# Attention with the exponentials stationary and [V, ones] moving, a bias table cut to reachable queries, and the spatial product dealt between gate products

## The edit

The units now go head by head, prompt queries and then image queries, each 512 wide. The exponentials (keys x 128 queries) are the stationary operand, and V of that key tile with a column of ones beside it is the moving one, 129 columns; output and row sum come out with queries in the partitions. Each pair of query tiles shares a PSUM bank that is first cleared by a product with zeros. VectorE inverts 4 columns of sums and scales 4 tiles of 128, and a transposing product of 4 tiles brings the output back to channels by tokens, which VectorE copies to its place. TensorE runs two steps behind the scores in place of one, with 4 places of exponentials in place of 3. The tokens of the image are reordered so that each local key tile has a contiguous range of query tiles that can see it: 3, 4, 4, 4, 2 and 1 of the 4, and scores, bias and exponentials are made for those alone. The bias table shrinks likewise (6 x 512 to 2304 columns), has four places in place of two, and its first tables load among the q, k, v slabs. The spatial product's 8 steps are placed one after each of the 8 gate products of the first gate slab, and w_pa's first slab gets another place.

```diff
+LOCAL_Q = [(0, 3), (0, 4), (0, 4), (0, 4), (2, 4), (3, 4)]
+NBIAS = sum(b - a for a, b in LOCAL_Q) * 128
+VW = 130
...
-        pt = [bf(108 * KB + i * KB, 512) for i in range(3)]
-        rc = [f32(112 * KB + i * 2 * KB, 512) for i in range(2)]
+        pt = [bf(at, 512) for at in (108 * KB, 109 * KB, 128 * KB + 512, 129 * KB + 512)]
+        on = [bf(at, 512) for at in (130 * KB + 512, 114 * KB + 512)]
+        rc = [f32(115 * KB + 512 + i * 16, 4) for i in range(2)]
         kcT = bf(116 * KB, NH * 512).rearrange("p (h t) -> p h t", t=512)
-        VC = bf(124 * KB, 4096).rearrange("p (t f) -> p t f", f=1024)
+        zeros = bf(203 * KB + 256, 258)
+        VC = bf(195 * KB, 4 * NH * VW).rearrange("p (t h d) -> p t h d", h=NH, d=VW)
...
+            if c0 == 2560:
+                slab_bias(2)
             QKV_ADA[c0] = [next(later)]
             slab_ada(*QKV_ADA[c0][0])
+            if c0 in (1536, 2048):
+                slab_bias((c0 - 1536) // 512)
         QKV_ADA[2560].append(next(later))
         slab_ada(*QKV_ADA[2560][1])
-        def slab_bias(h):
-            slab(("bias", h), (biasT_d[h], 0, 6, 512))
-
-        for h in range(2):
-            slab_bias(h)
+        slab_bias(3)
...
+        slab_bias(4, 5)
...
-                at = (66, 194)[key[1] % 2]
-                put(key, at, f"bias{key[1] % 2}", at)
+                at = (124, 66, 70.5, 110)[key[1] % 4]
+                put(key, at, f"bias{key[1] % 4}", at)
+            elif key == ("wpa", 0):
+                put(key, 108, "wpa0", "m108")
...
-        UNITS = []
-        for s_ in range(2):
-            for h in range(NH):
-                kts = [(kTP[:, h, s_ * 256 + kt * 128:s_ * 256 + (kt + 1) * 128],
-                        VP[:, s_ * 2 + kt, h * 128:(h + 1) * 128], None) for kt in range(2)]
-                UNITS.append((h, s_ * 256, 256, kts))
+        UNITS, STEPS = [], []
         for h in range(NH):
-            kts = [(kTS[:, h, j * 128:(j + 1) * 128], VS[:, j, h * 128:(h + 1) * 128], j) for j in range(6)]
-            kts += [(kcT[:, h, j * 128:(j + 1) * 128], VC[:, j, h * 128:(h + 1) * 128], None) for j in range(4)]
-            UNITS.append((h, 512, 512, kts))
+            for kind in range(2):
+                u = len(UNITS)
+                UNITS.append((h, kind * 512))
+                if kind == 0:
+                    for s_ in range(2):
+                        STEPS.append((u, "prompt", s_, 2 * s_, 2))
+                else:
+                    for j in range(4):
+                        STEPS.append((u, "cached", j, 0, 4))
+                    for j, (lo, hi) in enumerate(LOCAL_Q):
+                        STEPS.append((u, "local", j, lo, hi - lo))
...
+                    for t in range(4):
+                        G.dma_start(out=VC[:, t, :, 0:128], in_=cv_d[t * 128:(t + 1) * 128, :].rearrange("p (h d) -> p h d", d=128)).then_inc(
+                            *tick("vc", "in", t, n=16))
+                    mark("vc", "in")
+                    pool.wait_ge("pe", "xT", 2, 7)
+                    G.memset(zeros, 0.0)
+                    G.memset(VC[:, :, :, 128:129], 1.0)
+                    G.memset(VX[:, :, :, 128:129], 1.0).then_inc(*tick("pool", "ones"))
...
+            def scores(n):
+                u, kind, j, lo, nq = STEPS[n]
+                h, q0 = UNITS[u]
+                ps = bank(n % 3, "act", "exp", n)
+                if kind == "prompt":
+                    for kt in range(2):
+                        mm = T.matmul(ps[:, kt * 256:(kt + 1) * 256], lhsT=kTP[:, h, j * 256 + kt * 128:j * 256 + (kt + 1) * 128],
+                                      rhs=qT[:, h, j * 256:(j + 1) * 256], start=True, stop=True)
+                elif kind == "cached":
+                    mm = T.matmul(ps[:, 0:512], lhsT=kcT[:, h, j * 128:(j + 1) * 128], rhs=qT[:, h, 512:1024], start=True, stop=True)
+                else:
+                    w = nq * 128
                     bias, = slab_in_use(("bias", h))
-                behind = None
-                for i, (ka, va, ba) in enumerate(kts):
-                    n_ = nth[0]
-                    nth[0] += 1
-                    ps = bank(n_ % 3, "act", "exp", n_)
-                    mm = T.matmul(ps[:, 0:q], lhsT=ka, rhs=qT[:, h, q0:q0 + q], start=True, stop=(ba is None))
-                    if ba is not None:
-                        mm = T.matmul(ps[:, 0:q], lhsT=identb, rhs=bias[:, ba, :], start=False, stop=True)
-                    mm.then_inc(*tick("pe", "S", n_))
-                    if behind:
-                        pv(*behind)
-                    behind = (u, i, n_, q, va, i == len(kts) - 1)
-                pv(*behind)
-                if q0 == 512:
+                    T.matmul(ps[:, 0:w], lhsT=kTS[:, h, j * 128:(j + 1) * 128], rhs=qT[:, h, 512 + lo * 128:512 + (lo + nq) * 128],
+                             start=True, stop=False)
+                    mm = T.matmul(ps[:, 0:w], lhsT=identb, rhs=bias[:, 0, BIAS_AT[j]:BIAS_AT[j] + w], start=False, stop=True)
+                mm.then_inc(*tick("pe", "S", n))
+                if n == LAST_STEP[u] and kind == "local":
                     slab_done(("bias", h))
+
+            def weighted(n):
+                u, kind, j, lo, nq = STEPS[n]
+                h, q0 = UNITS[u]
+                pe.wait_ge("act", "exp", n)
+                if n == FIRST_STEP[u]:
+                    for i in range(2):
+                        ps = bank(3 + 2 * (u % 2) + i, "dve", "on", u, 2 * i + 1)
+                        T.matmul(ps[:, 0:258], lhsT=identb, rhs=zeros, start=True, stop=False)
+                if kind == "prompt":
+                    parts = [(j * 2 + qt, kt * 256 + qt * 128, VX[:, j * 2 + kt, h, 0:129]) for kt in range(2) for qt in range(2)]
+                else:
+                    v = (VC if kind == "cached" else VX)[:, j if kind == "cached" else 4 + j, h, 0:129]
+                    parts = [(lo + i, i * 128, v) for i in range(nq)]
+                for qt, at, v in parts:
+                    mm = T.matmul(banks[3 + 2 * (u % 2) + qt // 2][:, (qt % 2) * 129:(qt % 2) * 129 + 129], lhsT=pt[n % 4][:, at:at + 128], rhs=v,
+                                  start=False, stop=(CLOSES[(u, qt // 2)] == (n, qt) and (kind != "prompt" or at >= 256)))
+                mm.then_inc(*tick("pe", "pv", n))
+
+            def o_transposes(u):
+                pe.wait_ge("dve", "on", u, 3)
+                ps = bank(7, "dve", "oa", u)
+                for qt in range(4):
+                    mm = T.matmul(ps[:, qt * 128:(qt + 1) * 128], lhsT=on[u % 2][:, qt * 128:(qt + 1) * 128], rhs=identb,
+                                  start=True, stop=True)
+                mm.then_inc(*tick("pe", "oT", u))
+
+            for n in range(len(STEPS) + 2):
+                if n < len(STEPS):
+                    scores(n)
+                if n >= 2:
+                    weighted(n - 2)
+                    for u in range(len(UNITS) - 1):
+                        if n - 2 == LAST_STEP[u] + 5:
+                            o_transposes(u)
+            o_transposes(len(UNITS) - 1)
...
-            for t in range(8):
+
+
+            def spatial(t):
...
+                            if cq == 0 and br == 0:
+                                spatial(2 * j + tb)
...
-                            if cq == 0:
-                                act.wait_ge("pe", "sb", 7, 1)
-                            else:
+                            if cq > 0:
                                 act.wait_ge("dve", "m", cq - 1, j, tb)
...
+            def normalise(u):
+                h, q0 = UNITS[u]
+                r = rc[u % 2]
+                dve.wait_ge("pe", "pv", LAST_STEP[u])
+                if u >= 2:
+                    dve.wait_ge("pe", "oT", u - 2)
+                ob = [banks[3 + 2 * (u % 2) + i][:, 0:258].rearrange("p (a b) -> p a b", b=129) for i in range(2)]
+                for i in range(2):
+                    V.reciprocal(out=r[:, 2 * i:2 * i + 2], in_=ob[i][:, :, 128]).then_inc(*tick("dve", "rc", u, i))
+                for qt in range(4):
+                    dve.wait_ge("dve", "rc", u, qt // 2)
+                    V.tensor_scalar(out=on[u % 2][:, qt * 128:(qt + 1) * 128], in0=ob[qt // 2][:, qt % 2, 0:128],
+                                    scalar1=r[:, qt:qt + 1], scalar2=None, op0=ALU.mult).then_inc(*tick("dve", "on", u, qt))
+
+            def o_out(u):
+                h, q0 = UNITS[u]
+                dve.wait_ge("pe", "oT", u)
+                V.tensor_copy(out=qT[:, h, q0:q0 + 512], in_=banks[7][:, :]).then_inc(*tick("dve", "oa", u))
+
+            for u in range(len(UNITS)):
+                normalise(u)
+                o_out(u)
```

More of the change, by code:

```diff
@@ L84, in emit_program @@
     w_in = din("w_in", [18, 4, 128, 2048])
-    biasT_d = din("biasT", [NH, 128, 6, 512])
+    biasT_d = din("biasT", [NH, 128, 1, NBIAS])
     lnv_d = din("ln_v", [1, 1024])
@@ L178, in emit_program @@
         kTP = bf(148 * KB, NH * 512).rearrange("p (h t) -> p h t", t=512)
```

(116 more changed lines are left out.)

## What the kernel has to compute

```python
def context_attention(q, k, v):            # prompts: dense within 256 tokens
    s = einsum('bqhd,bkhd->bhqk', q, k) * ATTN_SCALE
    return einsum('bhqk,bkhd->bqhd', softmax(s), v)
...
def neighbourhood_attention(q, k, v, k_ctx, v_ctx, rpb):   # 16 rows x 64 columns
    # per query row: 8 rows of keys, 16 columns, learned bias; -inf elsewhere
    s_w = q . k_window * ATTN_SCALE + bias
    s_c = q . k_ctx * ATTN_SCALE            # and all 512 cached keys, no bias
    p = softmax(concat([s_w, s_c]))
    return p_w . v_window + p_c . v_ctx
...
def spatial_gating(u, vb, ln_g, w_s, b_s):
    vn = layer_norm(vb, ln_g)              # chunks of 128 positions, 8 groups
    s = einsum('gpq,bnqgc->bnpgc', w_s, vn) + b_s
    return u * s
...
def merge_branches(o_a, u, vb, ga, gb, P):
    o_b = spatial_gating(gelu(u), gelu(vb), ...)
    m = sigmoid(ga) * (o_a @ w_pa) + sigmoid(gb) * (o_b @ w_pb)
    return m @ w_o
```

## Where the time went without the edit

| what | before |
|---|---|
| time, median of 3 | 2012.26 us (2011.94 to 2012.72) |
| profiled execution: its time, and the span on the slowest core | 2013.88 us, 2012.8 us |
| TensorE busy in the span | 1860.3 us (92%) |
| VectorE busy | 453.8 us (23%) |
| ScalarE busy | 339.6 us (17%) |
| mean granted clock, core 0 | 0.963 |
| first score product of attention / last row-sum product starts | 351.9 us / 467.6 us |
| first / last matmul of the spatial product starts | 592.5 us / 604.0 us |

### Its profile

The page is one execution under the profiler, slowest core; times in us unless marked ns, Lnnn a source line. Parts: engine busy times, 40 slices in busy tenths (PEclk is TensorE's granted clock), DMA queues, the critical chain, the costliest instruction groups (busy, mean ns, idle before and its releaser), DMA issues.

```text
span 2012.8 us, 22211 instructions; the slowest of 8 cores (2006.7 to 2012.8 us)
## 1 busy us (share of the span) xinstructions
PE 1860.3 (92%) x8954; PEld 874.8 (43%) x9124; DVE 453.8 (23%) x748; ACT 339.6 (17%) x683; POOL 117.4 (6%) x141
## 2 busy tenths in 40 slices
PE   2459999798989999999998999999999999999998
PEld 2325544323444444444454444444444444444443
DVE  2323111742433212122454010011001000001024
ACT  4002111354311111100354000000000000001010
POOL 1000001000000000000001000000000000000000
PEclk9669999699999999999999999999999999999999
DMA  9999598742987776686658777886776864566857
GB/s 234 171 175 185 104 169 152 129 84 49 146 139 120 127 130 114 105 145 149 138 176 126 77 80 74 84 80 65 74 80 79 84 71 59 84 91 81 125 99 271
DMA packets 154308, 237.76 MB, mean 118 GB/s; under 512 B 3744, under 2 KB 116448, under 8 KB 149600
## 3 DMA queue, kind: packets, MB, share of 16 engines
q0 software_dynamic: 142448, 182.72, 65.2%
q1 hardware_dynamic: 10608, 45.22, 7.1%
q10 hardware_dynamic: 1152, 8.39, 1.1%
HBM read 398.03 MB, written 21.00 MB: 208 GB/s over the span
## 4 chain that ended last, share of the span: by engine, by line
PE 83%; DMA 9%; DVE 3%; issue 2%; ACT 1%; SPq 0%; DVEq 0%; ACTq 0%; POOLq 0%
PE bank L571 60%; PE bank L851 11%; DMA big<-w_ada 5%; PE bank L572 5%; DVE big L1200 1%; DMA big<-x1s 1%; PE bank L710 1%; PE bank L552 1%; PE bank L564 1%; PE bank L711 1%; PE bank L722 1%; DMA big<-xin 1%; DMA big<-w_down 1%; PE bank L624 1%; DMA big<-w_o 1%
## 5 line engine op out<-in xcount | busy, mean ns | idle before, releaser
L571 PE MATMUL bank<-big 128*128 128x512 bf16 x5686 | 1302.2, 378 | 19.9 <-DVE big L1310 5.0
L571 PEld LDWEIGHTS bank<-big 128*128 128x128 bf16 x5818 | 569.0, 98 | 688.6 <-issue 27.5
L851 PE MATMUL bank<-big 128*128 128x512 bf16 x1380 | 302.7, 379 | 4.0 <-DMA big<-w_down 1.3
L851 PEld LDWEIGHTS bank<-big 128*128 128x128 bf16 x1408 | 137.6, 98 | 169.1 <-issue 3.4
L1349 DVE TENSOR_TENSOR big<-bank,big 128x512 bf16<-128x512 f32 x88 | 60.8, 691 | 545.3 <-PE bank L572 538.5
L572 PE MATMUL bank<-big 128*128 128x512 bf16 x422 | 159.1, 377 | 0.9
L1039 ACT ACTIVATE big<-bank 128x512 f32<-128x512 f32 x88 | 52.6, 598 | 546.6 <-PE bank L572 546.6
L994 ACT ACTIVATE big<-bank 128x512 bf16<-128x512 f32 x64 | 38.2, 597 | 287.6 <-PE bank L572 287.6
L1063 DVE COPY big<-bank 128x512 f32<-128x512 f32 x24 | 16.6, 691 | 288.8 <-PE bank L552 288.6
L1361 DVE TENSOR_TENSOR big<-bank,big 128x512 f32<-128x512 f32 x32 | 22.1, 690 | 238.7 <-ACT big L1046 231.1
L957 ACT ACTIVATE big<-bank 128x512 bf16<-128x512 f32 (+1 forms) x112 | 57.5, 535 | 56.0 <-PE bank L722 28.9
(11 more groups left out here) (128 smaller groups left out, 783.7 us busy)
## 6 DMA issues: line engine op xcount, KB each, us to landing
big<-w_ada POOLq DMA_DIRECT2D x24, 2048.0 KB, 20.0
big<-w_in POOLq DMA_DIRECT2D x18, 2048.0 KB, 28.8
big<-w_gate POOLq DMA_DIRECT2D x22, 1024.0 KB, 16.8
big<-w_up POOLq DMA_DIRECT2D x22, 1024.0 KB, 21.8
big<-w_down POOLq DMA_DIRECT2D x14, 1408.0 KB, 14.1
big<-xin SPq DMA_DIRECT2D x18, 1024.0 KB, 11.3
x1s<-big ACTq DMA_DIRECT2D x8, 1024.0 KB, 5.6
big<-x1s SPq DMA_DIRECT2D x8, 1024.0 KB, 12.2
```

The lines of the kernel that those rows point to most:

```text
L571: T.matmul(ps, lhsT=lhs(k), rhs=rhs(k), start=(k == 0), stop=False)
L851: mm = T.matmul(ps[:, :], lhsT=actT[t // 4][:, k0 + k, (t % 4) * 128:(t % 4 + 1) * 128], rhs=w[:, k, :], start=(kk == 0 and k == 0), stop= ...
```

## On the chip

The kernel now needs 2.6% less time.

The changed kernel takes 1961.61 us (median of 4 runs, 1958.56 to 1964.38) against 2012.49 us for the kernel before in the same runs: ratio 0.9743, 95% interval 0.9731 to 0.9754, 50.9 us less. The profiled execution took 1958.56 us.

The account below looks back on a forecast made before the run. It took TensorE and ScalarE as nearly tied in attention once VectorE's wide reciprocals and the Exp waits go. 2012.3 - 49 (attention) - 6 (spatial product) + 1 (give-back) = 1958 us, 8 in 10 between 1944 and 1976.

Parts of the forecast that it names:

- both waits: Attention before: wide reciprocals take 28.0 us in the prompt part; 80 exponentials take about 82 us in the image part.
- Attention: Attention stage: falls from 116 us to 67 us, 49 us less.
- The price of the small products: Attention on TensorE: 50 products of 128 or 129 columns per head at 75 ns each, 3.75 us.
- The wide products: Attention on TensorE: 7,680 columns per head of scores, bias and zeroing at 0.23 us per 512 columns, 3.9 us.
- TensorE's work in a head: Attention: wide and small products sum to 7.7 us per head, 61 us for 8 heads.
- the 6 us allowed: Attention: steps where ScalarE is longer, first microseconds at a low clock and the last unit's tail add some 6 us.
- ScalarE nearly ties with TensorE: Attention: ScalarE needs some 52 us for exponentials, beside TensorE's 61 us, so they nearly tie.
- The spatial product: Stands alone for 12 us, 6.5 busy and 5.3 waiting; dealt between gate products only busy time stays, about 6 us less.
- The feared slow case: Attention: small products at half clock, each awaiting its weight load; 61 us becomes over 125, about 2020 us; slower 0.02.
- The give-back: Bias tables and DMA: smaller tables and room in the image part, so little given back, 1 us.

## Review

### Why the prediction was right, and where its terms were off

The forecast was 1958 us, within 1944 to 1976; the changed kernel takes 1961.6 us against 2012.5 us, ratio 0.974.

**The main cause is that TensorE no longer waits in attention for VectorE's wide reciprocals and for each Exp: attention gives 44 of the 56 us by which the mean core's span fell.** On the mean of the eight cores attention went from 115.2 to 71.2 us. The forecast named both waits. The runs split the gain as follows.

- *A second step of lead between the scores and the products with the exponentials, 16 us.* Put into the old kernel alone it took attention from 115.2 to 99.3 us; taken out of the new one it put it back from 71.2 to 88.0 us. In the changed kernel TensorE's listed wait for Exp was 13.0 us with one step and 2.7 us with two; in the old one it fell from 8.5 to 1.1 us.
- *Narrow normalising together with the dealt units and the new product shapes, about 21 us (from 99.3 us, the old kernel with two steps of lead, to 78.5 us, the changed one with all query tiles).* This is what the orientation buys. With the row sums across the partitions each query's sum is one number in a column of 2; before, it was repeated in 128 partitions and inverted 512 wide in 3.36 us and 256 wide in 1.75 us. That the reciprocal and not the product shape is the point was shown by leaving the orientation as it was: with lead and dealt units but wide reciprocals attention took 115.0 us and the kernel gained nothing (ratio 0.9995), TensorE waiting 23.2 us for VectorE; with the reciprocal cut to 2 columns and the division left out, a head, which had taken between 13.9 and 15.5 us, took 9.37 us, close to the 9.08 us of the changed kernel with all query tiles. No run has narrow normalising with the old order of units, so what the dealing adds by itself is not shown. The last wide reciprocal and multiply also held TensorE 3.6 us after attention, and that is gone.
- *Query tiles that cannot see a key tile left out, 7.3 us.* With all tiles the changed kernel's attention took 78.5 us, and TensorE's waits were nearly the same (11.0 us in place of 11.5), so it is TensorE's own work that was saved.

The Trainium skill, "VectorE: DVE Perf Modes", section "First, the fixed hardware budget", says that the reciprocal is an iterative divide with a repeat count of 8. The traces agree in direction: 3.36 us for 512 columns of reciprocal against 0.69 us for the multiply of the same shape.

**The terms.** Attention was forecast at 67 us, 49 us shorter, and took 71.2 us, 44 us shorter. That it came so near is in part luck: two errors of the sum cancel. The price of the small products, 75 ns each from a stretch of transposing products, was too dear: four with fresh weights follow each other in 0.23 us (415.32 to 415.55 below), 57 ns each. The wide products were taken at 0.23 us for 512 columns and run at 0.216 (16 gate products in 3.46 us). So TensorE's work in a head is 6.5 us (an estimate from these two figures) and not 7.7, which took some 9 us too much over 8 heads. In the other direction, the 6 us allowed for steps where ScalarE is longer, the start and the tail missed a wait. VectorE's program handles units strictly in turn, so the prompt unit's normalising stands behind the image unit's copy out, which stands behind its transposes, and TensorE then waits to transpose the prompt unit. The timeline of the changed kernel, core 5:

```profile
415.32 0.39 PE L777 MATMUL bank<-big 128*128 128x129 bf16 x4
...
415.55 0.39 PE L785 MATMUL bank<-big 128*128 128x128 bf16 x4
...
416.04 0.69 DVE L1276 CAST big<-bank 128x512 bf16<-128x512 f32 x1 [1.97 <-PE bank L785]
...
416.65 0.23 DVE L1267 RECIPROCAL big<-bank 128x2 f32<-128x2 f32 x2
...
416.92 1.13 DVE L1270 TENSOR_SCALAR big<-bank,big 128x128 bf16<-128x128 f32 x4
...
418.19 0.38 PE L785 MATMUL bank<-big 128*128 128x128 bf16 x4 [0.99 <-DVE big L1270]
```

And its sum over attention, in the waits of TensorE:

```profile
PE bank L785 <- DVE big L1270: 8.6, 8, 1.7
PE bank L770 <- ACT big L1024: 2.7, 8, 1.1
```

The first is 1 us for each head. A head takes 8.28 us (390.99 less 382.71, the starts of two copies out), so 1.8 us of it are waits and gaps, 14 us over 8 heads; with some 4 us of start and tail that is 12 us more than the 6 us allowed. ScalarE nearly ties with TensorE in work, as forecast: 49.6 us of Exps beside some 52 us. Yet TensorE is held by it for only 2.7 us of listed waits, and more by VectorE, which has 33 us of work: what counts is the order in which VectorE's program takes it.

The Trainium skill, "TensorE: Matmul & The Clock Gate", section "Back-to-back issue gap", gives a gap of N/2.4 + 2.5 ns for a single product and, for a stream with its weight loads, 81 ns at 128 columns. By the first form 129 columns take 56 ns, an estimate from the page's formula. The trace agrees with that one, with fresh weights for each product: 57 ns.

The spatial product was forecast to bring 6 us, its 5.3 us of waiting and a little more. Put back alone in the changed kernel it cost 8.7 us. The mis-sized term is the time it was thought to keep when dealt, its 6.5 us of busy time: alone, its 64 products stretched from 592.5 to 605.5 us, since VectorE's additions and the multiplies behind them set their pace (12.4 us of those 13.0); dealt, 8 of them take 0.44 us and all 64 take 3.5 us. VectorE's work fits beside the gate products. That leaves 2.7 of the 11.4 us gained between attention and the transposes, for which the 3.6 us of waiting behind the last wide reciprocal are the likely source; no run took that by itself.

The feared slow case, the clock held at half by thin feeding, did not occur: the clock stands at 1.00 from 360 to 420 us, nearly to attention's end, where TensorE is busy 7.7 to 8.7 of 10 us. The other kernels show no single figure of TensorE that goes with a low clock. With the old orientation, dealt units and wide reciprocals it was 6.7 of 10 us busy, waited 3.3 us at each head and was granted about 0.83. In the old prompt part it was 6.0 to 7.0 of 10 us busy, with waits of at most 1.5 us but one after another, and was granted 0.50 for most of it. With one step of lead in the changed kernel it was 7.3 to 7.7 of 10 us busy, with waits of at most 1.7 us, and was granted 1.00 from 370 to 440 us.

The give-back, put at 1 us, may be the 1.4 us by which attention starts later, now that the first bias tables load among the q, k, v slabs; that was not tested. In attention TensorE waited for no bias table. At the metric the gain is smaller than on the mean core, 50.9 against 56.2 us, since the metric is the slowest core. In the profiled run before it stood 3.3 us above the mean of its cores (2012.8 against 2009.5), in the four runs after 4.2, 4.7, 6.2 and 8.3 us. But the kernel before, in 15 runs of the two later sessions, had 2.3 to 7.4 us, so this spread is not shown to be the change's. Part of it arises far behind attention: from the fp32 transposes to the down products the cores of the profiled run after took 708.4 to 714.7 us. The core with the longest span (713.4 us there) waited 4.5 us for VectorE ahead of the feed-forward layer, one of the 708.4 us 2.0 us. The kernel before has the same wait, 5.0 us on a core that took 715.0 us for the stretch and 2.0 us on others. Why cores differ there was not tried.

### What to carry to other kernels

If a softmax's row sums come out repeated over all partitions, look at what the reciprocal costs before counting matmul columns: turning the product so that queries lie in the partitions makes it a few columns wide, and the ones column rides with V. What it is worth depends on who waits: the wide reciprocals held the prompt part for its 35 us, while the image part was held by the short lead. Before dealing short and long units in turn, compare the work that frees the long unit's output bank with the length of the short units: with 3.36 + 0.69 us of it the dealing undid here the whole gain of the deeper lead. A lead between scores and weighted products must cover the exponential and its hand-over, and an engine that serves two units strictly in turn can give a wait back at each change of unit.

### What the runs showed of the hardware that was not expected

- A product of 129 columns with weights of its own followed the one before it after 57 ns (four in 0.23 us), though the weight load's own duration is 99 ns: the loads did not show in the spacing.
- An engine far from full can hold the whole stage: VectorE had 7 of 10 us with the wide reciprocals and dealt units, and TensorE stood 23.2 us for it; the clock at 0.83 came on top.
- A wait of 8.9 us for one late bias table left the products behind it at half clock for 3.5 us (0.43 us for 512 columns, then 0.216), and the head took 10.6 us longer: a stall cost more than its length.
